# Expert routing inside the merge stage, tile by tile, in place of a routing stage of its own

### What does this kernel compute?

```python
h  = x + (sigmoid(ga) * (attn_o @ w_pa) + sigmoid(gb) * (pool_o @ w_pb)) @ w_o
xn = rmsnorm(h, ln2)
gl = xn @ w_rg + b_rg                      # 4 groups, the best one is taken
gsel = argmax(gl); p_g = softmax(gl)[gsel]
el = (xn @ w_re + b_re)[group gsel]        # its 8 experts
top_v, top_i = top_k(el, 2)
wts = p_g * softmax(top_v)
y = h + sum over both of wts * ((silu(xn @ w_gate[e]) * (xn @ w_up[e])) @ w_down[e])
```

### Which lines change?

Merge's step for tile t also chooses experts for tile t - 3 and ranks the rows of tile t - 4. `rank` multiplies the choices by a triangular matrix and by ones, for the place of each row in its expert's list. GpSimd compares places with slot numbers 0 to 255, and `fill_lists` multiplies these one-hot rows by four values (tile number, lane, and the weight in two parts), so that a product adds each row's values into its slot; sums over tiles stay in SBUF as `found`. After the last tile they are turned into row numbers and shares. The stores of y and of the normed rows are issued by SyncE and no longer by GpSimd, logits aren't stored, the copies of new rows are issued between the tiles, the squares go to `xn` and not to `junk`, and DVE's and SyncE's loops are unrolled. The first expert's weights are loaded once the last pooling product is made, into space that pooling weights and raw weights had. The lists, the identity and the counts stay in SBUF for the experts. The overflow stage builds its DRAM list only if there is an overflow.

```diff
@@ merge_and_route: SyncE @@
+            def store(t, s):
+                n = NS if is_last(t) else P
+                sp.wait_ge(h_done, t + 1)
+                sp.dma_start(y_out[bass.ds(t * P + P, n), :], xh[0:n, s, :]).then_inc(h_stored[s], 16)
+                sp.wait_ge(normed, t + 1)
+                sp.dma_start(xn_out[rows(t), :], xn[:, :]).then_inc(n_stored, 16)
...
+            sp.dma_start(y_out[0:P, :], x[0:P, :]).then_inc(copied, 16)
...
+                for dst, src in pairs[t::TILES]:
+                    sp.dma_start(dst, src).then_inc(copied, 16)
+            sp.wait_ge(p_product, TILES)
+            raw.load(sp, 0, lambda part: None)
+            for t in (TILES - 2, TILES - 1):
+                store(t, t % 2)
...
@@ merge_and_route: GpSimd, in place of its stores @@
+            def place(u):
+                s = u % 2
+                pool.wait_ge(rank_there, u + 1)
+                wait(pool, listed, u)
+                for k in range(2):
+                    pool.tensor_scalar(at_slot[:, k, :], kept.number, rank_of[:, s, k:k + 1], None, ALU.is_equal)
+                pool.wait_ge(shared, u + 1)
+                pool.tensor_tensor(values[:, :, :, :], e12[:, s, :, None, :].broadcast_to([P, 2, WORDS, NE]),
+                                   words[:, s, :, :, None].broadcast_to([P, 2, WORDS, NE]), ALU.mult).then_inc(valued, 1)
+                pool.tensor_copy(kept.rank[:, u, :], rank_of[:, s, :])
+                pool.tensor_copy(kept.order[:, u, :], order[:, s, :])
+                pool.tensor_copy(kept.weight[:, u, :], weight[:, s, :]).then_inc(noted, 1)
...
@@ merge_and_route: TensorE @@
+            def rank(u):
+                pe.wait_ge(chosen, u + 1)
+                wait(pe, rank_read, u)
+                pe.matmul(ps_a[:, 0, 0:NE], before, sel[:, :], start=True, stop=False)
+                pe.matmul(ps_a[:, 0, 0:NE], ones, acc[:, :], start=False, stop=True).then_inc(ranked, 1)
+
+            def add_up():
+                pe.wait_ge(h_done, TILES)
+                pe.matmul(ps_o[:, 0, 0:NE], ones, sel[:, :], start=True, stop=False)
+                pe.matmul(ps_o[:, 0, 0:NE], ones, acc[:, :], start=False, stop=True).then_inc(totalled, 1)
+
+            def fill_lists(u):
+                pe.wait_ge(valued, u + 1)
+                wait(pe, added, u)
+                for half in range(2):
+                    for k in range(2):
+                        last = pe.matmul(ps_a[:, 1, half * P:(half + 1) * P], at_slot[:, k, half * P:(half + 1) * P],
+                                         values[:, k].rearrange("p w e -> p (w e)"), start=(k == 0), stop=(k == 1))
+                last.then_inc(listed, 1)
...
-            pe.wait_ge(consts_in, 96)
+                if isinstance(t, int) and t == 0:
+                    pe.wait_ge(ident_there, 16)
...
+                if there(t - 3):
+                    if there(t):
+                        pe.wait_ge(gated, 2 * t + 2)
+                    if isinstance(t, int) and t == 3:
+                        pe.wait_ge(sums_done, 1)
+                    rank(t - 3)
+                    if is_last(t - 3):
+                        add_up()
+                if there(t - 4):
+                    fill_lists(t - 4)
...
@@ merge_and_route: ScalarE @@
-                act.activation(junk[:, :], xh[:, s, :], ACT.Square, accum_out=ss[:, :]).then_inc(squared, 1)
+                wait(act, n_turned, t)
+                wait(act, n_stored, 16 * t)
+                act.activation(xn[:, :], xh[:, s, :], ACT.Square, accum_out=ss[:, :]).then_inc(squared, 1)
...
+            def exponentials(u):
+                act.wait_ge(dropped, u + 1)
+                wait(act, shared, u)
+                act.activation(low[:, :], low[:, :], ACT.Exp, accum_out=e_sum[:, :])
+                act.activation(e_drop[:, :], drop[:, :], ACT.Exp).then_inc(exped, 1)
...
@@ merge_and_route: VectorE @@
+            def then(ins):
+
+                nonlocal n_route
+                n_route += 1
+                ins.then_inc(route_step, 1)
+                dve.wait_ge(route_step, n_route)
...
+            def pick_first(out, scratch, first, values, best, number):
+
+                then(dve.scalar_tensor_tensor(scratch, values, best, number, ALU.is_equal, ALU.mult))
+                then(dve.tensor_reduce(first, scratch, AX.X, ALU.max))
+                then(dve.tensor_scalar(out, scratch, first, None, ALU.is_equal))
+
+            def choose(u):
+                s = u % 2
+                gl = logits[:, s, 0:EG]
+                by_group = el[:, :].rearrange("p (g e) -> p g e", g=EG)
+                dve.wait_ge(l_done, u + 1)
+                wait(dve, noted, u - 1)
+                wait(dve, exped, u)
+                if u:
+                    then(dve.tensor_tensor(acc[:, :], acc[:, :].bitcast(F32), sel[:, :].bitcast(F32), ALU.add))
+                then(dve.tensor_reduce(gmax[:, :], gl, AX.X, ALU.max))
+                then(dve.tensor_scalar(low[:, :], gl, gmax[:, 0:1], None, ALU.subtract))
+                pick_first(g_pick[:, :], g_off[:, :], g_first[:, :], gl, gmax[:, 0:1], kept.first_g)
+                then(dve.tensor_scalar(g_off[:, :], g_pick[:, :], 1.0, 1e30, ALU.subtract, ALU.mult))
+                then(dve.tensor_tensor(by_group, logits[:, s, EG:NL].rearrange("p (g e) -> p g e", g=EG), g_pick[:, :, None].broadcast_to([P, EG, EPG]), ALU.mult))
+                then(dve.tensor_tensor(by_group, by_group, g_off[:, :, None].broadcast_to([P, EG, EPG]), ALU.add))
+                then(dve.max(best[:, :], el[:, :]))
+                dve.tensor_tensor(drop[:, :], best[:, 1:2], best[:, 0:1], ALU.subtract).then_inc(dropped, 1)
+                pick_first(e12[:, s, 0, :], e_pick[:, :], order[:, s, 0:1], el[:, :], best[:, 0:1], kept.first_e)
+                then(dve.scalar_tensor_tensor(el[:, :], e12[:, s, 0, :], -3e38, el[:, :], ALU.mult, ALU.add))
+                pick_first(e12[:, s, 1, :], e_pick[:, :], order[:, s, 1:2], el[:, :], best[:, 1:2], kept.first_e)
+                if is_last(u):
+                    dve.memset(e12[NS:2 * NS, s, :, :], 0.0)
+                    then(dve.memset(e12[2 * NS:P, s, :, :], 0.0))
+                dve.tensor_tensor(sel[:, :], e12[:, s, 0, :], e12[:, s, 1, :], ALU.add).then_inc(chosen, 1)
+
+            def rank_rows(u):
+                s = u % 2
+                dve.wait_ge(ranked, u + 1)
+                wait(dve, noted, u - 1)
+                dve.tensor_tensor(ranks[:, :, :], e12[:, s, :, :], ps_a[:, 0, None, 0:NE].broadcast_to([P, 2, NE]), ALU.mult).then_inc(rank_read, 1)
+                dve.wait_ge(rank_read, u + 1)
+                dve.tensor_reduce(rank_of[:, s, :], ranks[:, :, :], AX.X, ALU.add).then_inc(rank_there, 1)
+
+            def shares(u):
+                s = u % 2
+                dve.wait_ge(exped, u + 1)
+                wait(dve, noted, u - 1)
+                if u == 0:
+                    dve.wait_ge(lane_set, 1)
+                then(dve.scalar_tensor_tensor(w_den[:, :], e_drop[:, :], 1.0, e_sum[:, :], ALU.add, ALU.mult))
+                then(dve.reciprocal(weight[:, s, 0:1], w_den[:, :]))
+                then(dve.tensor_tensor(weight[:, s, 1:2], weight[:, s, 0:1], e_drop[:, :], ALU.mult))
+                then(dve.tensor_copy(words[:, s, :, 2].bitcast(F32R), weight[:, s, :]))
+                dve.memset(words[:, s, :, 0], float(u + 1))
+                dve.tensor_tensor(words[:, s, :, 3], weight[:, s, :], words[:, s, :, 2], ALU.subtract).then_inc(shared, 1)
+
+            def add_lists(u):
+                dve.wait_ge(listed, u + 1)
+                dve.tensor_tensor(found[:, :, :, :].rearrange("p h w e -> p (h w e)"), found[:, :, :, :].rearrange("p h w e -> p (h w e)"),
+                                  ps_a[:, 1, 0:2 * P], ALU.add).then_inc(added, 1)
...
@@ its step: rank_rows and shares of tile t - 4 after the split of mT, choose(t - 3) between mix and the output sum, add_lists(t - 4) last @@
...
+            rank_rows(TILES - 1)
+            shares(TILES - 1)
+            dve.wait_ge(totalled, 1)
+            then(dve.tensor_copy(kept.total[:, :], ps_o[:, 0, 0:NE]))
+            then(dve.tensor_copy(kept.counts[:, 0:NE], kept.total[:, :]))
+            then(dve.tensor_scalar(second[:, 0, PADE:], kept.total[:, :], float(P), None, ALU.is_gt))
...
+            then(dve.tensor_scalar(empty[:, :, :], found[:, :, 0, :], 0.0, kept.lane, ALU.is_equal, ALU.mult))
+            then(dve.scalar_tensor_tensor(row[:, :, :], found[:, :, 0, :], float(P), found[:, :, 1, :], ALU.mult, ALU.add))
+            then(dve.tensor_scalar(by_expert(kept.rows_in[:, :]), row[:, :, :], float(P), 0.0, ALU.subtract, ALU.max))
+            then(dve.tensor_tensor(by_expert(kept.rows_out[:, :]), row[:, :, :], empty[:, :, :], ALU.add))
+            then(dve.tensor_tensor(by_expert(kept.share[:, :]), found[:, :, 2, :], found[:, :, 3, :], ALU.add))
...
@@ routing() is left out whole; experts() @@
```

(123 more changed lines are left out.)

473 lines of the change are left out of this document (184 added, 289 removed).

### What did one profiled run look like?

How to read it: one execution, slowest core, us unless ns; L and a number is a source line. 1 busy time by engine, 2 the same in 40 slices (tenths; PEclk the granted TensorE clock), 3 DMA queues, 4 the chain that set the end, 5 groups by cost and what they waited for, 6 DMA issues and landing times. The chain is left out here.

```text
span 2850.2 us, 39614 instructions
## 1 busy us (share of the span) xinstructions
PE 2515.5 (88%) x13479; PEld 2149.9 (75%) x13480; DVE 1266.9 (44%) x1733; ACT 1015.4 (36%) x1671; POOL 366.9 (13%) x445
## 2 busy tenths in 40 slices
PE   7999998978999999986999993067998999998997
PEld 7999998976888888864888872046777777776775
DVE  3334442114332522215444442266566656657562
ACT  4321111213332422223222220065565655556552
POOL 1000000001121211000000000412111121112120
PEclk9999999988999999997999995579999999999998
DMA  8877655649555664526444436078778886769672
GB/s 310 301 276 258 233 202 185 249 171 335 189 164 189 207 197 165 196 91 227 158 149 146 152 118 217 6 244 291 231 268 266 278 275 219 268 216 328 222 263 69
DMA packets 232528, 607.82 MB, mean 213 GB/s; under 512 B 34070, under 2 KB 77278, under 8 KB 218294
## 3 DMA queue, kind: packets, MB, share of 16 engines
q1 hardware_dynamic: 194278, 487.23, 48.7%
q0 software_dynamic: 32384, 113.40, 12.8%
q10 hardware_dynamic: 5776, 5.98, 0.6%
HBM read 487.58 MB, written 155.00 MB: 225 GB/s over the span
## 5 line engine op out<-in xcount | busy, mean ns | idle before, releaser
L517 PE MATMUL proj_acc<-proj_w_hi,proj_xs 128*128 128x384 f32 (+1 forms) x2176 | 448.6, 325 | 15.0 <-DMA proj_xs<-xT 12.1
L2057 DVE TENSOR_TENSOR moe_gu_lo<-raw_gu,moe_gu_hi 128x1024 fp32r<-128x1024 f32 x256 | 305.9, 1221 | 217.4 <-ACT moe_gu_hi L1978 216.0
L840 PE MATMUL attn_gate_ps<-attn_w_hi,attn_xs 128*128 128x512 f32 x1088 | 373.0, 415 | 8.9 <-DVE attn_w_lo L957 8.4
L517 PEld LDWEIGHTS proj_acc<-proj_w_hi,proj_xs 128*128 128x128 f32 x2176 | 368.2, 191 | 15.8 <-issue 12.4
L1909 PE MATMUL moe_gu<-moe_gu_hi,moe_xT_m 128*128 128x512 f32 x1024 | 351.1, 415 | 29.8 <-DVEq L2091 17.7
L1978 ACT ACTIVATE moe_gu_hi<-raw_gu 128x1024 fp32r<-128x1024 f32 x256 | 264.1, 1054 | 160.4 <-DMA moe_counts<-counts 73.0
L1909 PEld LDWEIGHTS moe_gu<-moe_gu_hi,moe_xT_m 128*128 128x128 f32 x1024 | 201.8, 197 | 84.6 <-DVE moe_d_lo L2057 23.7
L517 PE MATMUL proj_acc<-proj_w_lo,proj_xs 128*128 128x384 f32 (+1 forms) x1088 | 264.0, 324 | 0.0
L840 PEld LDWEIGHTS attn_gate_ps<-attn_w_hi,attn_xs 128*128 128x128 f32 x1088 | 207.0, 195 | 52.3 <-issue 10.0
L840 PE MATMUL attn_gate_ps<-attn_w_lo,attn_xs 128*128 128x512 f32 x544 | 225.4, 414 | 0.0
L1909 PE MATMUL moe_gu<-moe_gu_lo,moe_xT_m 128*128 128x512 f32 x512 | 209.7, 410 | 0.0
(11 more groups left out here) (262 smaller groups left out, 3833.8 us busy)
## 6 DMA issues: line engine op xcount, KB each, us to landing
raw_gu<-w_gate SPq DMA_DIRECT2D x64, 1024.0 KB, 5.4
raw_gu<-w_up SPq DMA_DIRECT2D x64, 1024.0 KB, 8.0
raw_d<-w_down SPq DMA_DIRECT2D x64, 1024.0 KB, 12.9
proj_xs<-xT SPq DMA_DIRECT2D x51, 1024.0 KB, 5.2
attn_xs<-xT SPq DMA_DIRECT2D x34, 1024.0 KB, 5.0
xT<-proj_xs SPq DMA_DIRECT2D x17, 1024.0 KB, 4.9
proj_w_raw<-w_in POOLq DMA_DIRECT2D x24, 384.0 KB, 7.9
proj_xin<-x SPq DMA_DIRECT2D x17, 512.0 KB, 5.7
```

The source lines that it names most:

```text
L517: last = pe.matmul(acc[:, q, b, 0:nb], xs[:, q, xp, c, :], w[:, c, b * nb:(b + 1) * nb], start=(c == 0 and i == 0), stop=(c == KC - 1 and ...
L840: last = pe.matmul(ps_gate[:, half, :], xs[:, tile % 2, part, c, :], w[:, half, c, :], start=(i % PER == 0), stop=(i % PER == PER - 1))
L2057: dve.tensor_tensor(lo, raw, hi.bitcast(F32), ALU.subtract).then_inc(w_lo, 1)
```

### How long did it take before?

| | us |
|---|---|
| median of 3 runs (lowest, highest) | 2842.51 (2841.44, 2842.92) |
| the profiled execution, its own time | 2851.75 |
| its span in the profile | 2850.2 |
| TensorE busy in the span | 2515.5 (88%) |
| VectorE busy | 1266.9 (44%) |
| ScalarE busy | 1015.4 (36%) |
| GpSimd busy | 366.9 (13%) |
| mean DMA rate | 213 GB/s |

### What was predicted before the run?

TensorE bounds merge and is nearly idle between merge and experts. First expert product at 1733+9+13+6+15 = 1776, 97 us less; the end 2 less; 2842.5 less 99, plus 4, gives 2748 us, range 2732 to 2778.

### What happened to the run time?

Change in run time: -3.5%.

| | before | after |
|---|---|---|
| median, us | 2842.72 | 2748.23 |
| lowest, highest | 2841.44, 2868.19 | 2747.82, 2750.45 |
| the profiled execution, its own time | 2851.75 | 2750.45 |
| its span | 2850.2 | 2748.7 |
| TensorE busy in the span | 88% | 92% |

The medians differ by 94.5 us (2748.23 is 0.9668 of 2842.72). The ratio estimated from all runs is 0.9645, with a 95% interval of 0.9615 to 0.9675; of 2842.72 us that is 101 us less, between 92 and 109. One of the four executions of before took 2868.19 us, which moves the ratio and hardly the median; all of after lie within 3 us. The profiled execution of before was itself 9 us over its median, and the two spans differ by 101.5 us.

A forecast was written before the change was run, and what follows sets the result against it.

The forecast's parts named there:

- Choosing fits into a wait of VectorE: In merge, 19 operations that choose experts, 4.1 us a tile, fall where VectorE waits 4.00 us for the output product.
- TensorE's new matmuls cost 12 us over 17 tiles: In merge, six small added matmuls take about 0.7 us a tile, so merge grows by 12 us over 17 tiles.
- An earlier start gives 3 us back: At merge's start no constants are awaited, which returns about 3 us of merge's 12 us growth.
- A tail of 13 us, then a block boundary of 6.4: Behind merge, the last tile's routing and list arithmetic take about 13 us, then a block boundary like the earlier 6.4 us.
- The gather's 15 us, with weights there already: At the experts' start, first index copy to first product takes 14.7 us as before, with weights already loaded.
- The end: At the kernel's end, an index load is no longer issued, saving 2 us.
- The 4 us added for unforeseen waits: Allowance of 4 us for unforeseen waits in merge, raising the forecast from 2744 to 2748 us.
- The way to slower: In merge, VectorE's chain misses its waits: 17 tiles at 7 us give 119 us, about 2863 us; slower 0.03.

### Why the forecast came true, and which of its terms did not

The forecast was 2748 us, and 2748.23 were measured. The main cause of the gain (94.5 us by the medians, 101 by the ratio over all runs): routing stood as a stage of its own between merge and the experts, in which TensorE did 5.9 us of work in 140.3 us, and now most of it is done while merge keeps TensorE busy. What is left between the last logits and the first expert product is 31.9 us. That the overlap does it, and not the cheaper way to make lists, was shown by a kernel with the same on-chip routing left behind merge: 1.0029 times the kernel before (1.0006 to 1.0052), no gain at all. On-chip routing of all 17 tiles at once behind merge was not tried; a part of the gain might be had that way too.

**Choosing fits into a wait of VectorE.** Right. VectorE used to wait 4.00 us in each step for the output product; the 19 operations took 4.3 us, and a step grew by 0.34 us in all. Doing them twice, 4.5 us more work, made a step 6.35 us longer, so the wait is used up: VectorE still has idle time (busy 67%), but not at that place. An operation on one tile's 32 columns took 0.19 us, and one on the 544 columns of all 17 tiles, as the old stage did it, 0.72. So tile by tile is the dearer way to do this work (17 times 0.19 is 3.2 us); it is paid in time that was idle. The Trainium skill, in "VectorE: DVE Perf Modes", section "The TRN2 errata — SBUF-src ops pay a fixed extra latency per instruction", gives (N + 151)/0.96 ns for an fp32 tensor-tensor operation of N columns. The traces agree, with these two durations.

**TensorE's new matmuls cost 12 us over 17 tiles.** Mis-sized. They do take 0.70 us a tile, as said, but about half of it falls where TensorE waited for the logits anyway (0.3 to 0.5 us). The 16 steps between the first and the last output sum grew by 5.2 us (375.6 to 380.8). About 1.6 us of that is one step in which the granted clock fell to 0.93.

**An earlier start gives 3 us back.** This step failed. TensorE no longer waited for six constants but for the identity, and its first matmul came 11.7 us after the block's first transfer and not 14.0. But the next thing that it needed came no sooner: it then waited 4.97 us for the split attention tile, which VectorE made only after its gates had landed (rows of after):

```profile
1308.67 1.22 DVE L1704 SCALAR_TENSOR_TENSOR merge_gates<-merge_gates,merge_p_ps 128x1024 f32<-128x1024 f32 x1 [3.85 <-DMA merge_gates<-z_gb]
1309.81 0.42 DVE L1612 TENSOR_TENSOR merge_aT<-merge_turn,merge_aT 128x256 fp32r<-128x256 f32 x1
...
1310.28 5.49 PE L1428 MATMUL merge_a_ps<-merge_w_ao,merge_aT 128*128 128x512 f32 x12 [4.97 <-DVE merge_aT L1612]
```

The change itself delayed these gates: it put the loads of the routing constants and a copy of rows ahead of them in SyncE's queue, and the first of the two loads was issued 17.8 us after the block's first transfer and not 13.3. From the block's first transfer to the first output sum it took 64.7 us, 0.9 more than before. From the last output sum to the last logits it took 12.3 us and not 11.0. The errors had opposite signs: merge grew by 7.5 us (5.2, 0.9 and 1.3), where 9 were forecast.

**A tail of 13 us, then a block boundary of 6.4.** The sum was near and both parts were off. The last tile's routing took 16.2 us, since three engines hand over in turn (VectorE, TensorE, VectorE, GpSimd, TensorE, VectorE), and the slot comparison alone took 1.83 us on GpSimd. The boundary took 1.1 us. As the rows read, the earlier 6.4 held the landing of a store that had just been issued, while the last store is now issued 23 us before the tail's end and lands during it; this was not tested by itself. 17.3 us against 19.

**The gather's 15 us, with weights there already.** Right, 14.6 us. Loading the first expert's weights only at the experts' start made the stretch from the last list operation to the first product 10 us longer; its time, 0.9642 of the kernel before (0.9622 to 0.9663), is too near the 0.9645 of the changed kernel to show that.

**The end.** 2 us were forecast for the index load that is no longer issued, and 1.8 were measured from the last scatter of results on. The other 1.2 us of the 3.0 between the first expert product and the end have no cause shown; the kernel with routing behind merge took another 4.9 us less in that stretch, with the same experts stage.

**A miss that cancelled.** 97 us were forecast for the time of the first expert product and 98.5 came in the trace, or 100.9 without the 2.4 us by which merge's block began later. With the end, the trace gives 101.5 (103.9) where 99 were forecast; the ratio over all runs gives 101, and the medians 94.5. The 4 us added for unforeseen waits have no counterpart in the trace. They brought the forecast saving to 94.5 us, just where the medians lie, but the medians differ by 7 us less than the two profiled executions, since that of before was 9 us over its median. So the mechanism was right, and the hit to a quarter of a microsecond was luck.

**The way to slower** (none of VectorE's work fits, 7 us a tile, 2863 us) did not happen in merge, but its price is near that of routing that is not overlapped: one tile alone takes 8.0 us, and the kernel with all of it behind merge took 2861.89. That these two times agree so well is partly chance, as the kernel before took 2855.58 beside that run and 2842.51 where the forecast started.

What the old stage was made of, shown by taking parts out of the old kernel: its 34 scatters of list entries, 46.5 us of span (ratio 0.9823, 0.9800 to 0.9845), and a wait of 11.64 us for an exponential behind copies in ScalarE's queue. With the copies issued behind the exponentials the stretch was 10.5 us shorter in the trace (ratio 0.9956, 0.9925 to 0.9988): 9.0 from that wait and 1.6 from loads that landed sooner. Its first 20 us, spent on loads that came only after the logits, are read from the trace and were not tried.

### What carries over to other kernels?

A serial stage in which the main engine stands still is worth more than any share of busy time says: look for its work's inputs tile by tile, and for a wait in the stage before that is long enough. Size the new work against that one wait and not against the engine's idle share: here 4.3 us fitted into 4.0 us almost free, and the next 4.5 us cost 6.35 a step. Before rewriting such a stage, read its chain: an activation behind a queue of copies cost 9 us of this one, and undoing it was two moved lines. And when you count on an earlier start, follow the chain to the first result; here another wait took its place, and the change's own new loads had made that one longer.

### What did the runs show of the hardware that was not expected?

- With a wait of 3.8 us once in each step of 30.7 us, TensorE's granted clock was 0.90 in the window from 1500 to 1600, against 1.00 in the changed kernel, where no wait in that window was over 0.33 us. The 24 matmuls behind the wait took 7.78 us, against 5.73. A delay of 4.5 us so cost 6.35. The Trainium skill, in "TensorE: Matmul & The Clock Gate", section "Part 1: The HAM clock gate", says that the engine falls to half its clock when idle and that activity releases it; the traces agree, with 0.50 in the stretch in which TensorE did almost nothing, and 0.90, between the levels 1.2 and 2.4 GHz, as a mean over the window of the doubled choosing.
- The length of a wait doesn't tell alone. In one of 14 steps of the changed kernel the clock fell behind a wait of 0.26 us: it was 0.51 from 1470 to 1472, 0.63 in the next 2 us and 1.00 after, and 24 matmuls took 7.00 us. With the first weights loaded late it was two steps of 14, behind waits of 0.33 and 0.42 us. The kernel before waited 0.29 to 0.48 us in each of these steps and stayed at 1.00 in all. What TensorE did before the wait differs: 16 matmuls of 36 columns before, and behind these six more small ones (32 and 128 columns) after. That these are the cause is not shown. TensorE was hardly idle there, so idleness, as that section has it, doesn't explain this fall, and the measurement decides.
- Scatters of 128 entries of 64 bytes were issued every 1.27 or 1.28 us, in busy pieces of 0.97 with 0.30 between them, and nothing hid them: 34 of them were 46.5 us.
- Medians of the unchanged kernel differed from one session to the next (2842.72, 2850.39 and 2855.58 us), by more than some of the effects here. So a time is best compared as a ratio to runs of the kernel before beside it.
